# Two blocks of weights to a DRAM row, and loads of 2 MB from the output projection on

## The edit

- A DRAM slot holds two blocks side by side: `SLOT` is 2 x 2048 + 128 columns, so a partition's row is 16896 bytes. A block is the first or the second half of a row (8 KB at a pitch of 16896 bytes). Two blocks of one slab share a slot; `PARTS` lists the blocks and `WHERE` says in which slot and half each lies.
- From block 171 on (`PAIRED`: the third block of out slab 1, the first index behind the start of out, in steps of two, at which the ring stands at place 0) two blocks of a slot are one load of 2 MB, 16 KB per partition, into a **pair** of places. A down slab's eleventh block is a load of its own into a pair. The last pair of the kernel is two loads, the last block two parts, as before.
- There are six pairs: two in `more`, which takes the memory of `x_pack` and waits for the last split step (`SPLIT_END`), and four in places 0 to 7 of the ring. A pair is free when PE has used both blocks (`FREE`).
- `ffn_in` follows the load six behind out slab 0 in place of nine.

```diff
-SLOT = 2048
+BLOCK = 2048
+SLOT = 2 * BLOCK + 128
...
+    for q in range(-(-k_tiles * cols // BLOCK)):
+        PARTS.append(("slab", len(SLABS), q))
+        WHERE.append((len(SLOTS) + q // 2, q % 2))
...
-LOADS = [(at, 0, columns(b)) for at, b in enumerate(BLOCKS)]
-LOADS[-1:] = [(len(BLOCKS) - 1, h, min(STEP, columns(BLOCKS[-1]) - h * STEP)) for h in range(N_STEPS - FIRST_STEP[-2])]
...
+PAIRED = BLOCKS.index(_plain)
+while PAIRED % RING:
+    PAIRED += 2
+SPARE = 2
+PAIRS = [RING + 2 * u for u in range(SPARE)] + [2 * u for u in range(RING // 2)]
...
+    if _at < PAIRED:
+        PLACE[_at] = _at % RING
+        _parts = [(_at, 0, columns(_b))]
+        _next = _at + 1
+    else:
+        assert WHERE[_b][1] == 0
+        PLACE[_at] = PAIRS[_pair % len(PAIRS)]
+        _pair += 1
+        _next = _at + 1
+        _parts = [(_at, 0, columns(_b))]
+        if _next < len(BLOCKS) and WHERE[BLOCKS[_next]] == (WHERE[_b][0], 1):
+            PLACE[_next] = PLACE[_at] + 1
+            _next += 1
+            if _next < len(BLOCKS) - 1:
+                _parts = [(_at, 0, columns(_b) + columns(BLOCKS[_at + 1]))]
+            else:
+                _parts = [(_at, 0, columns(_b)), (_at + 1, 0, columns(BLOCKS[_at + 1]))]
+        if _next == len(BLOCKS):
+            _parts = [(_at, h, min(STEP, columns(_b) - h * STEP)) for h in range(N_STEPS - FIRST_STEP[_at])]
+    for _part in _parts:
+        LOADS.append(_part)
+        FREE.append(max([_holds.get(PLACE[_at], SPLIT_END if PLACE[_at] >= RING else 0)]
+                        + [_holds.get(PLACE[a], 0) for a in range(_at, _next)]))
...
-FFN_ROWS_BEHIND = LOAD_OF[LAST["slab", SLAB_OF["out", 0]]] + RING
+FFN_ROWS_BEHIND = LOAD_OF[LAST["slab", SLAB_OF["out", 0]]] + 6
...
+        at_pack = place[0]
+        more = sb("w_more", [4 * SPARE, STEP])
+        end = place[0]
+        place[0] = at_pack
         x_pack = sb("x_pack", [KT, 2, XT], F32R)
+        place[0] = max(end, place[0])
...
-                if at >= RING:
-                    sp.wait_ge(used, FIRST_STEP[at - RING + 1])
-                to = raw[:, 2 * (at % RING) + first:2 * (at % RING + 1)].rearrange("p s c -> p (s c)")[:, 0:cols]
-                sp.dma_start(to, A["weights"][BLOCKS[at], :, first * STEP:first * STEP + cols]
+                if FREE[n]:
+                    sp.wait_ge(used, FREE[n])
+                slot, half = WHERE[BLOCKS[at]]
+                begin = half * BLOCK + first * STEP
+                place_at = 2 * PLACE[at] + first
+                where = raw[:, place_at:] if PLACE[at] < RING else more[:, place_at - 2 * RING:]
+                sp.dma_start(where.rearrange("p s c -> p (s c)")[:, 0:cols], A["weights"][slot, :, begin:begin + cols]
```

More of the change, by code:

```diff
@@ L71 @@
 SLABS, SLOTS, BLOCKS = [], [("dt", 0, 0)], [0]
+PARTS, WHERE = [("dt", 0, 0)], [(0, 0)]
 BATCHES = ((0, 1), (2, 3), (4, 5), (6,), (7,))
@@ L96, in _slabs @@
 def _slabs(kind, i):
-    first = len(SLOTS)
+    first = len(PARTS)
     if kind == "branch":
@@ L103, in _slabs @@
         _slab(kind, i, 4 if kind == "poolw" else KT)
-    return range(first, len(SLOTS))
+    return range(first, len(PARTS))
 _split = [b for i in SPLIT_ORDER for b in _slabs("z", i)]
@@ L118 @@
     _done = _upto
-_behind = len(SLOTS)
+_behind = len(PARTS)
 for _part in BEHIND_GROUPS:
     _slabs(*_part)
+_plain = len(PARTS)
 for _r in range(4):
@@ L128 @@
 N_SLOTS = len(SLOTS)
-BLOCKS.extend(range(_behind, N_SLOTS))
+BLOCKS.extend(range(_behind, len(PARTS)))
 def columns(b):
-    what, n, part = SLOTS[b]
+    what, n, part = PARTS[b]
     if what == "dt":
@@ L137, in columns @@
     _, _, k_tiles, cols = SLABS[n]
-    return min(SLOT, (k_tiles - part * (SLOT // cols)) * cols)
+    return min(BLOCK, k_tiles * cols - part * BLOCK)
 STEPS, STEP_AT, FIRST_STEP = [], [], []
 for _at, _b in enumerate(BLOCKS):
-    _what, _n, _part = SLOTS[_b]
+    _what, _n, _part = PARTS[_b]
     FIRST_STEP.append(len(STEPS))
@@ L149 @@
 FIRST_STEP.append(N_STEPS)
-LOADS = [(at, 0, columns(b)) for at, b in enumerate(BLOCKS)]
-LOADS[-1:] = [(len(BLOCKS) - 1, h, min(STEP, columns(BLOCKS[-1]) - h * STEP)) for h in range(N_STEPS - FIRST_STEP[-2])]
-LOAD_OF = [max(n for n, (at, first, _) in enumerate(LOADS) if at == a and first <= h) for a, h in STEP_AT]
+PAIRED = BLOCKS.index(_plain)
[3 more added lines that the diff above has]
+PAIRS = [RING + 2 * u for u in range(SPARE)] + [2 * u for u in range(RING // 2)]
+SPLIT_END = 1 + max(s for s, (what, n, _) in enumerate(STEPS) if what == "slab" and SLABS[n][0] == "z" and SLABS[n][1] in SPLIT_ORDER)
+PLACE, LOADS, FREE, _holds, _pair = {}, [], [], {}, 0
+_at = 0
+while _at < len(BLOCKS):
+    _b = BLOCKS[_at]
+    if _at < PAIRED:
[21 more added lines that the diff above has]
+                        + [_holds.get(PLACE[a], 0) for a in range(_at, _next)]))
+    for a in range(_at, _next):
+        _holds[PLACE[a]] = FIRST_STEP[a + 1]
+    _at = _next
+LOAD_OF = [max(n for n, (at, first, _) in enumerate(LOADS) if at < a or at == a and first <= h) for a, h in STEP_AT]
 def signal_of(load):
     at, first, _ = LOADS[load]
-    return 2 * (at % RING) + first
+    return 2 * PLACE[at] + first
 def landed(s):
@@ L171, in place_of @@
     at, h = STEP_AT[s]
-    return 2 * (at % RING) + h
+    return 2 * PLACE[at] + h
 SLAB_OF = {(kind, i): n for n, (kind, i, _, _) in enumerate(SLABS)}
@@ L479, in bass_hybrid_layer @@
         y_sums = ssd[:, 0:GT * Q].rearrange("p (t c) -> p t c", c=Q)
-        raw_in = [sem(f"raw_in{i}") for i in range(2 * RING)]
+        raw_in = [sem(f"raw_in{i}") for i in range(2 * (RING + 2 * SPARE))]
         hi_ready, lo_dve, lo_pool, used = sem("hi_ready"), sem("lo_dve"), sem("lo_pool"), sem("used")
@@ L671, in slab_slot @@
                 pe.wait_ge(raw_in[signal], landings)
+                weights = raw[:, place_of(s)] if place_of(s) < 2 * RING else more[:, place_of(s) - 2 * RING]
                 if part == 0:
@@ L678, in slab_slot @@
                     ins = pe.matmul(acc_of(n)[at:at + slab_tokens(n), 0:cols], standing(kind, i, k),
-                                    raw[:, place_of(s), j * cols:(j + 1) * cols], start=k < 2, stop=k >= k_tiles - 2)
+                                    weights[:, j * cols:(j + 1) * cols], start=k < 2, stop=k >= k_tiles - 2)
                 ins.then_inc(used, 1)
```

## The computation

```python
proj = x @ w_in                                   # 2048 -> z | x, B, C | dt | pool input | gates
z, xbc, dt_raw, pool_in, gate_raw = jnp.split(proj, IN_SPLITS, axis=-1)
y   = ssd_scan(silu(causal_dwconv(xbc)), dt, ...) # Mamba-2 state-space scan
y_a = gated_rmsnorm(y, z, norm_w) @ w_br          # 4096 -> 2048, "branch"
y_b = pool_mix(pool_in, ...)                      # four 512 x 512 maps, "poolw"
mix = (g_a * y_a + g_b * y_b) @ w_out             # 2048 -> 2048, "out"
x1  = layer_norm(ALPHA * x + mix, ln1_g, ln1_b)
h   = causal_dwconv(x1 @ w_up, s_ffn, ...)        # 2048 -> 11008, "up"
x2  = layer_norm(ALPHA * x1 + (silu(hg) * hv) @ w_down, ln2_g, ln2_b)   # 5504 -> 2048, "down"
```

## Baseline

| what | us |
|---|---|
| median of three runs | 1005.92 (1004.35 to 1006.24) |
| the profiled execution | 1007.12 |
| span of its slowest core (core 1) | 1005.3 |
| spans of all cores | 998.2 to 1005.3 |
| PE busy, core 1 | 832.0 |
| DVE, ACT, POOL busy | 294.5, 241.7, 284.0 |
| moved by DMA | 335.86 MB, mean 334 GB/s |

### Its profile

One profiled execution on the slowest core, in us unless ns is written; L12 is line 12 of the kernel. 1 busy time (PEld: TensorE's weight loads), 2 busy tenths in 40 slices (PEclk: granted clock), 3 DMA queues, 4 the chain that ended last, 5 costly groups with the idle time before them and its releaser, 6 DMA issues.

```text
span 1005.3 us, 13689 instructions; the slowest of 8 cores (998.2 to 1005.3 us)
## 1 busy us (share of the span) xinstructions
PE 832.0 (83%) x5638; PEld 429.3 (43%) x5638; DVE 294.5 (29%) x594; ACT 241.7 (24%) x378; POOL 284.0 (28%) x440
## 2 busy tenths in 40 slices
PE   8799999999999999999989767666666666666664
PEld 6577666666666666666643112111111111111111
DVE  4641535454534163545434040000000000000012
ACT  4133434344425252445231011000000000000000
POOL 2235352625352425252520012222222222200001
PEclk9999999999999999999999979999999999999998
DMA  8999999999999999999999999999999999999997
GB/s 288 339 344 335 336 340 341 342 334 338 333 329 335 344 347 321 342 337 341 320 332 342 342 334 343 343 339 338 338 345 335 346 336 343 338 331 333 323 340 257
DMA packets 47662, 335.86 MB, mean 334 GB/s; under 512 B 5296, under 2 KB 6384, under 8 KB 8048
## 3 DMA queue, kind: packets, MB, share of 16 engines
q1 hardware_dynamic: 47312, 333.92, 98.1%
q10 hardware_dynamic: 288, 1.06, 0.4%
HBM read 329.90 MB, written 5.06 MB: 333 GB/s over the span
## 4 chain that ended last, share of the span: by engine, by line
PE 54%; DMA 41%; DVE 3%; SPq 1%; issue 1%; ACT 0%; ACTq 0%; DVEq 0%
DMA w_raw<-in_weights 41%; PE acc L678 26%; PE grp L689 8%; PE grp L690 7%; PE grp L691 7%; PE turned L710 2%; PE ssd L797 1%; PE ssd L767 1%; PE ssd L787 1%; DVE x L1080 1%; PE ssd L734 0%; DVE w_low L994 0%; DVE dt_steps L1024 0%; SPq L586 0%; PE ssd L752 0%
## 5 line engine op out<-in xcount | busy, mean ns | idle before, releaser
L678 PE MATMUL acc<-w_raw,x 128*36 128x512 f32 (+1 forms) x704 | 171.4, 602 | 90.7 <-DMA w_raw<-in_weights 85.9
L689 PE MATMUL grp<-x_pack,w_high 128*128 128x258 f32 x640 | 186.4, 291 | 1.6 <-DVE w_low L994 1.6
L690 PE MATMUL grp<-x_pack,w_high 128*128 128x258 f32 x640 | 182.5, 285 | 0.0
L691 PE MATMUL grp<-x_pack,w_low 128*128 128x258 f32 x640 | 180.6, 282 | 0.0
L1315 POOL TENSOR_TENSOR w_low<-w_raw,w_high 128x384 fp32r<-128x384 f32 x81 | 108.8, 1351 | 230.4 <-ACT w_high L845 230.4
L678 PE MATMUL acc<-w_raw,x_back 128*50 128x512 f32 x704 | 164.3, 601 | 0.0
L689 PEld LDWEIGHTS grp<-x_pack,w_high 128*128 128x128 f32 x640 | 120.8, 189 | 29.4 <-issue 24.8
L678 PE MATMUL acc<-w_raw,hidden 128*36 128x512 f32 x344 | 86.3, 608 | 46.1 <-DMA w_raw<-in_weights 46.1
L678 PEld LDWEIGHTS acc<-w_raw,x 128*36 128x36 f32 x704 | 34.4, 114 | 209.3 <-DMA w_raw<-in_weights 158.2
L691 PEld LDWEIGHTS grp<-x_pack,w_low 128*128 128x128 f32 x640 | 122.6, 192 | 0.0
L690 PEld LDWEIGHTS grp<-x_pack,w_high 128*128 128x128 f32 x640 | 121.8, 190 | 0.0
(11 more groups left out here) (210 smaller groups left out, 717.8 us busy)
## 6 DMA issues: line engine op xcount, KB each, us to landing
w_raw<-in_weights SPq DMA_DIRECT2D x306, 1024.0 KB, 17.1
w_raw<-in_weights SPq DMA_DIRECT2D x3, 768.0 KB, 26.0
state_s<-in_state SPq DMA_DIRECT2D x1, 2048.0 KB, 16.1
out_ssm_p<-state_p SPq DMA_DIRECT2D x1, 2048.0 KB, 23.0
out_ssm_s<-state_s SPq DMA_DIRECT2D x1, 2048.0 KB, 24.7
x_raw<-in_x ACTq DMA_DIRECT2D x2, 516.0 KB, 9.0
x_raw<-in_x SPq DMA_DIRECT2D x2, 516.0 KB, 10.6
w_raw<-in_weights SPq DMA_DIRECT2D x2, 512.0 KB, 15.0
```

The lines of the kernel that those rows point to most:

```text
L678: ins = pe.matmul(acc_of(n)[at:at + slab_tokens(n), 0:cols], standing(kind, i, k), raw[:, place_of(s), j * cols:(j + 1) * cols], start=k < ...
L689: pe.matmul(out, whi[:, SPLITS[s] % HIGHS, c], x_pack[:, k, 0, :], start=first, stop=False)
L690: pe.matmul(out, whi[:, SPLITS[s] % HIGHS, c], x_pack[:, k, 1, :], start=False, stop=False)
L691: ins = pe.matmul(out, wlo[:, place_of(s), c], x_pack[:, k, 0, :], start=False, stop=last)
```

## Timing with the edit

Run time went down by 0.59%.

The changed kernel takes **999.92 us** (median of 6 runs, 999.63 to 1021.28), the kernel before 1006.0 us beside it on the same chip. The ratio is 0.9941, 95% interval [0.9927, 0.9955]: **5.9 us faster**, where 2.6 us were forecast. (One set of four runs fell on a chip on which two cores held back every run, those of the kernel before included, at 1043.5 us, so it gives no ratio here; its four changed kernels took 1042.6, 1039.3, 1040.5 and 1032.7 us, and three of them were run again on another chip.)

What follows compares the result with a forecast made beforehand. The prediction took one full DMA queue, bytes divided by a rate, to bound the kernel. Its terms summed -0.8 - 1.4 - 0.4 = -2.6 us, from 1005.9 to 1003.3 us; own range 1000 to 1007, wide range 988 to 1016.

Steps and rivals of the forecast that it cites:

- (1): Paired stretch from block 171: 141 loads become 74, halving the time between packets and loads; -0.8 us, bounds 0 and -1.7.
- (2): Three 768 KB loads reading 6 KB of each 8 KB row: the new step removes their slowdown; -1.4 us, bounds 0 and -1.9.
- (3): Half rows of the first load (dt) and the last two loads; -0.4 us taken, range 0 to -0.8.
- (4): First 171 single loads, contiguous blocks becoming rows with a gap behind each: 0, each per cent of rate 5.3 us.
- (5): 2 MB loads with 16 KB rows: no gain, no loss, 0; 0.3% either way allowed, 1.3 us.
- (6): Four more places, twelve blocks in use instead of nine: earlier issue worth 0, no new wait binds.
- (8): SP's wait for branch_added, now behind load 174: both awaited events over by 548.5 us, twelve blocks ahead in the queue; 0.
- (7): PE waits for 2 MB pairs landing every 6.2 us; its lag is caught up before the end; 0.
- the higher rate: Rival: larger rows let DMA run at 347 GB/s, -11 to -21 us, 984 to 995, middle 990; chance 0.20.
- Gaps cost: Rival: gaps behind rows slow the 171 single loads, perhaps paired rows too; 1014 to 1018, middle 1016; chance 0.20.
- It does nothing: Rival: neither row step nor size matters, time stays 1005.9 us; chance 0.12.
- The clock: Rival: PE's doubled waits lower its clock; low for four fifths of the tail costs 47 us, 1053; chance 0.03.

Runs made afterwards that it cites:

- larger transfers alone: Kernel before with 2 MB loads into pairs, each from two contiguous 1 MB blocks, so rows stay 8 KB; ratio 0.9998.
- contiguous: Kernel before with only its three 768 KB loads and the last block's two parts stored contiguously; 1004.92 us, ratio 0.9979.
- long rows alone: Kernel before with 2 MB loads into pairs from contiguous 16 KB rows, all single and 768 KB loads stored as before; ratio 0.9983.
- last slab single: Changed kernel with its last down slab loaded block by block; 1002.88 us against 1011.86 for the kernel before, ratio 0.9918.
- step alone: Changed kernel's row pitch of 16896 bytes, but every load one 1 MB block into the ring of nine; 1004.34 us against 1007.0 before, ratio 0.9969.

## Review

### Why the prediction was right in sign and short in size

The median lies just under the forecast's own range (1000 to 1007) and inside the wide one (988 to 1016). By the steps:

- **What bounds the kernel** held: DMA share 0.99 to 1.00 in every stage but the last, and PE slack behind 620 us large enough to take a clock of 0.91.
- **(1) Fewer transfers, -0.8:** not found. The larger transfers alone leave the up stretch at 338.75 GB/s, no better than 339.6 and 339.75 on that chip. Its bound of 0 is the value, so 0.8 of the 2.6 us forecast stood for nothing. The queue's share stays 99.6% as in the earlier trace rows, so nothing between packets was given back.
- **(2) and (3) Partial loads, -1.8 together:** right in size as a sum, by two edits, -2.1 (contiguous) and -3.1 us (step), of which the rates from 880 to 960 us show 1.9 and 1.6. The reading behind it, a row step of a power of two that leaves out part of the memory, holds for the partial loads: four kernels with such a step lose 1.6 to 2.2 us, five without it -0.4 to 0.7. As a rule for all loads it fell: the 171 single loads without the gap read 8 KB of each 16 KB and lose nothing (337.25 GB/s). Why 6 KB rows suffer from that step and 8 KB rows don't is open. The part of (3) at the start brought nothing: by 100 us the eight cores have 32.30 MB on the mean in both kernels.
- **(4) Single loads with a gap, 0:** 336.6 against 337.5 GB/s, at most 1.0 us lost by 500 us. The kernels without a gap lie between 337.0 and 337.5, those with one between 336.6 and 337.25, so little of that is the gap's. PE still has no wait for weights ahead of 500 us.
- **(5) Rows of 16 KB, 0: the step that failed.** I had read "no gain" off one load of 2 MB that shared its windows with other traffic. The long rows alone bring 341.75 against 339.6 and 339.75 GB/s on the same chip, 0.6%; over the 431 us of the paired stretch that is 2.6 us, twice the 1.3 that I had allowed. In the changed kernel's own trace the up stretch gains 2.5 us, and the down stretch 2.9, of which 80 x (1 - 331.75 / 340) = 1.9 is the dip and the rest the rate above 340. By the prediction's own sign for being wrong in the main, a rate that moves by over 1%, this stays just under the limit: from 340.0 to 343.25 is 0.96%.
- **(6) and (8) Places, ffn rows, 0:** held. SP's waits are 855 us in all (618.1 + 237.1) against 846, the ffn rows go out at 549.38 without a wait, as worked out, and 2 MB loads land 32 us after issue, inside the 31 to 37 foretold.
- **(7) PE's waits for 2 MB, 0: failed at the very end.** In the stretch it held: half as many waits, about twice as long. Behind the last pair it didn't: on five of eight cores PE had not caught up, and on the slowest one the 38 last matmuls ran partly at the lower level, 10.47 us against 8.77. The last load was issued between 956.17 and 957.07 and a load of its size takes 27.1 us, so it landed near 984, and PE ended at 975.95 + 10.47 = 986.42. The kernel with the last slab single puts the waits at the end back; its gain of about 2 us is not clear of the intervals.

Of the rivals, **the higher rate** was half right: the mechanism is longer rows, not fewer transfers, and it is worth 0.6 to 1%, not the 2.7% of the window behind the state load. **Gaps cost** fell: it needed a loss of 0.5% between 100 and 500 us, and 0.3% at most was lost, and kernels without the gap lost up to half of that. **It does nothing** is excluded by the interval. **The clock**: I gave it a clock near 1.00 and it fell to 0.91, at waits of 2.0 us on the mean and up to 4.0, where waits of 1.1 us, up to 2.6, had left it up. The kernel with the larger transfers alone has the same pairs and 0.92. The Trainium skill's TensorE: Matmul & The Clock Gate, section HAM oscillation, describes a kernel that its waits for DMA throttle anew at each tile, and here the trace agrees with it in kind. The price was where the estimate put it, nil, as long as DMA binds (0.91 is the lower level for (1 - 0.91) / 0.5 = 18% of the time, where 63% would have made PE bind); the one place where it shows is the last burst, 10.47 - 8.77 = 1.7 us on the slowest core.

Added up, the step alone (-3.1) and the long rows alone (-1.7) make 4.8 of the 5.9 us. The rest is the two together, or the spread of the chips; the runs don't separate these.

### What to carry to other kernels

Where one DMA queue was full, the number of transfers was worth nothing here, but the contiguous length of a row was worth 0.6%: read the rate in a stretch that holds only that form of load, on one chip, against both forms. Pack partial rows, or give them another step than a power of two; judge them over a stretch that is longer than one load takes to land. Make the last few loads small again: on five of eight cores here, PE, which waits longer per load, hadn't caught up at the end, partly at a lower clock, and at the end nothing covers that.

### What the runs showed that I had not expected

- Rows of 16 KB load 0.6% faster than 8 KB rows with a full queue (341.75 against 339.6 and 339.75 GB/s, one chip); rows of 32 KB no faster than 16 KB (341.9 against 341.6, one chip).
- Rows of 6 KB at a step of 8 or 16 KB cost 1.6 to 2.2 us for three loads of 768 KB, but rows of 8 KB at a step of 16 KB cost nothing (337.25 GB/s against 337.5). Packed, or at 16.5 KB, the 6 KB rows cost 0.7 us at most.
- Loads by pairs, with PE's waits at 2.0 us in place of 1.1, brought the granted clock from 0.99 to 0.91, and loads of 4 MB to 0.77 on one core; DMA stayed full all the same (343.25 and 341 GB/s).
